# The up map's activation parts in one 512-column product, added up by ACT and DVE

## The edit

In the up map a chunk's high weights now meet `xa[:, c, :, 0:SEQ]`, the high part and the low part of the activation, in one product of 2x256 columns; it writes the 512 columns of a bank. The low weights' product adds to the first 256 of them. ACT copies the second side to SBUF, DVE adds the first side to it, DVE takes relu and square in one instruction, and ACT and DVE cut the result into its two parts. The buffers that hold the tokens for the w_out map, the memory output map and the ffn's down map get a row stride of TOK = 272 instead of 256 (`xm`, `xf` in place of `xb`). At the start TensorE runs 18 and 16 transposes of the identity into a side bank, the second half of the memory's turning is put between the two tiles of the first pair, the first weight block is loaded in two parts, and ACT loads its table ahead of the first copy.

```diff
+        xm = over("xm", [P, DC, 2, TOK])
+        xf = over("xf", [P, FF_CH, 2, TOK])
...
+                if k == 0:
+                    sp.dma_start(narrow(b)[:, 0:4], kvv[:, 0:4, 0:256]).then_inc(first_in, 16)
+                    mem_part(1)
+                    sp.dma_start(narrow(b)[:, 4:8], kvv[:, 4:8, 0:256]).then_inc(loaded[b % RAW], 32)
...
@@ pair
+                            if opens and u == 1 and between is not None:
+                                between()
-                            o = tile_ps(ts + u, n)
+                            o = tile_ps(ts + u, 2 * SEQ if wide else n)
...
+                                if wide:
+                                    nc.tensor.matmul(o.rearrange("p (a n) -> p a n", a=2), hi, xa[:, c, :, 0:SEQ], start=opens and ci == 0, stop=False)
+                                    ins = nc.tensor.matmul(o[:, 0:SEQ], lo, x_hi, start=False, stop=closes and ci == 3)
+                                    continue
                                 nc.tensor.matmul(o, hi, x_hi, start=opens and ci == 0, stop=False)
                                 nc.tensor.matmul(o, hi, x_lo, start=False, stop=False)
                                 ins = nc.tensor.matmul(o, lo, x_hi, start=False, stop=closes and ci == 3)
...
@@ tensor, start
+            def spin(n, key):
+                for _ in range(n):
+                    nc.tensor.transpose(step_bank(key)[:, 0:P], ident[:], ident[:])
...
-            for s in range(4):
+            spin(18, ("memT", 0))
+            for s in range(2):
                 mem_turn(s)
+            spin(16, ("memT", 2))
+            def turn_second():
+                for s in range(2, 4):
+                    mem_turn(s)
...
-            straight(ph["kvk"], 0, 2, from_xb, SEQ, ready=mem_chunk)
+            pair(f.b0, 0, f.t0, 0, from_xb, SEQ, ready=mem_chunk, between=turn_second)
+            straight(f, 1, 1, from_xb, SEQ)
...
-            groups(ph["out"], held(xb), POOL_FIRST, ready_mix)
+            groups(ph["out"], held(xm), POOL_FIRST, ready_mix)
...
@@ mlp_up
-                    pair(..., from_xa(SEQ), SEQ)
+                    pair(..., from_xa(SEQ), SEQ, wide=True)
...
-            kept = held(xb, O_MEM)
+            kept = held(xf, O_MEM)
...
-                    group(..., held(xb), FF_FOURS,
+                    group(..., held(xf), FF_FOURS,
...
@@ scalar
             act.wait_ge(consts, 3)
+            load_sqrt()
...
@@ scalar, ev_up
-                        wait_tile_taken(act, ts + u - 2, td)
-                        nc.scalar.activation(rt[:, u], tile_ps(ts + u, SEQ), ACT.Relu).then_inc(act_half, 1)
+                        copy(rt[:, u], ps[:, (ts + u) % BANKS, SEQ:2 * SEQ]).then_inc(up_half, 1)
                     for u in range(2):
-                        act.wait_ge(act_half, n + HALVES["mlp"])
-                        nc.scalar.activation(xh[..., 0, 0:SEQ], rt[:, u:u + 1, :], ACT.Square).then_inc(xb_hi, 1)
+                        act.wait_ge(up_squared, n)
+                        copy(xh[..., 0, 0:SEQ], ut[:, u:u + 1, :]).then_inc(xb_hi, 1)
...
@@ vector, ev_up
-                        dve.wait_ge(act_half, n + HALVES["mlp"])
-                        free(V.tensor_tensor(ut[:, u], rt[:, u], rt[:, u], ALU.mult), ts + u)
+                        dve.wait_ge(up_half, g * 16 + i * 4 + (t + u + 1))
+                        add_halves(ut[:, u], ts + u, rt[:, u])
                     for u in range(2):
                         wait_tile_taken(dve, ts + u, td)
+                        V.scalar_tensor_tensor(out=ut[:, u], in0=ut[:, u], scalar=0.0, in1=ut[:, u], op0=ALU.max, op1=ALU.mult).then_inc(up_squared, 1)
+                    for u in range(2):
                         dve.wait_ge(xb_hi, g * 16 + i * 4 + (XB["mlp"] + t + u + 1))
                         V.tensor_tensor(xh[..., 1, 0:SEQ], ut[:, u:u + 1, :], xh[..., 0, 0:SEQ].bitcast(F32), ALU.subtract).then_inc(xb_lo, 1)
+            def add_halves(dst, ts, src):
+                free(V.tensor_tensor(dst, tile_ps(ts, SEQ), src, ALU.add), ts)
```

More of the change, by code:

```diff
@@ L253, in program @@
         m2 = reg(2048, 2, SEQ)
-        lng, ln_rows = reg(11264, D), reg(13312, D)
-        qx = reg(15360, H_MEM, SEQ)
-        O_MEM = 17
+        lng, ln_rows = reg(12032, D), reg(14080, D)
+        qx = reg(10880, H_MEM, SEQ)
+        O_MEM = 16
         sq8 = st[:, 0:8].rearrange("p (a b) -> p a b", a=2)
@@ L279, in program @@
         consts = sem("consts")
+        first_in = sem("first_in")
         mem_in = [sem(f"mem_in{s}") for s in range(4)]
@@ L297, in program @@
         act_half = sem("act_half")
+        up_half, up_squared = sem("up_half"), sem("up_squared")
         xb_hi, xb_lo = sem("xb_hi"), sem("xb_lo")
@@ L330, in program @@
         DIAG = {"nf": 0, "l0": 1, "l1": 2, "l2": 3}
-        HALVES = {"r": 0, "mlp": 8, "ffn": 72}
+        HALVES = {"r": 0, "ffn": 8}
         TURNED = {"xT": 0, "n2T": 16, "nfT": 24, "l0T": 32, "l1T": 40}
@@ L432, in _ @@
             b = ph["kvk"].b0
-            for k, before in enumerate(((0,), (1, 2), (3,), ())):
+            for k, before in enumerate(((0,), (2,), (3,), ())):
                 for s in before:
@@ L436, in _ @@
                 q, kb = k // 2, k % 2
-                load(b + k, 0, [(narrow(b + k), kvv[:, 8 * kb:8 * kb + 8, 256 * q:256 * q + 256])])
+                if k == 0:
+                    sp.dma_start(narrow(b)[:, 0:4], kvv[:, 0:4, 0:256]).then_inc(first_in, 16)
+                    mem_part(1)
+                    sp.dma_start(narrow(b)[:, 4:8], kvv[:, 4:8, 0:256]).then_inc(loaded[b % RAW], 32)
+                else:
+                    load(b + k, 0, [(narrow(b + k), kvv[:, 8 * kb:8 * kb + 8, 256 * q:256 * q + 256])])
             for s in range(2):
@@ L625, in open_tile, with pair @@
                     pe.wait_ge(bank_free[t % BANKS], td + t // BANKS)
-            def pair(bs, bd, ts, td, rhs, n, blocks=EIGHTS, ready=None, one=False):
+            def pair(bs, bd, ts, td, rhs, n, blocks=EIGHTS, ready=None, one=False, between=None, wide=False):
                 for bi, chunks in enumerate(blocks):
@@ L799, in _ @@
             side[0] = tokens()
-            straight(ph["kvk"], 0, 2, from_xb, SEQ, ready=mem_chunk)
+            f = ph["kvk"]
+            pair(f.b0, 0, f.t0, 0, from_xb, SEQ, ready=mem_chunk, between=turn_second)
+            straight(f, 1, 1, from_xb, SEQ)
             group(ph["kvv"].b0, 0, ph["kvv"].t0, 0, held(xb))
@@ L962, in mlp_up @@
                 for q in range(2):
-                    pair(f.b0 + 2 * q, g * 32 + i * 4, f.t0 + 2 * q, g * 6 + i, from_xa(SEQ), SEQ)
+                    pair(f.b0 + 2 * q, g * 32 + i * 4, f.t0 + 2 * q, g * 6 + i, from_xa(SEQ), SEQ, wide=True)
             def mlp_down(g, i):
@@ L978, in _ @@
             side[0] = n2_side()
-            straight(f, 0, 2, from_xa(SEQ), SEQ, ready=turned("n2T"))
+            for q in range(2):
+                pair(f.b0 + 2 * q, 0, f.t0 + 2 * q, 0, from_xa(SEQ), SEQ, ready=turned("n2T") if q == 0 else None, wide=True)
             finish()
-            run(f, 2, 6, from_xa(SEQ), SEQ)
+            with pe.Fori(1, 4) as i:
+                mlp_up(0, i)
             mlp_down(0, 0)
@@ L1250, in ffn_down @@
                 for q in range(1 if g == 1 and i == 1 else 2):
-                    group(fb + 44 + 6 * q, g * 68 + i * 12, ft + 44 + 2 * q, g * 13 + i, held(xb), FF_FOURS,
+                    group(fb + 44 + 6 * q, g * 68 + i * 12, ft + 44 + 2 * q, g * 13 + i, held(xf), FF_FOURS,
                           ready=hidden if q == 0 and i == 0 else None, seed=2 * i + q if g == 0 else None)
@@ L1279, in _ @@
                     ffn_down(g, i)
-            p0, t0, lhs = 2 * (fb + 68 + 44 + 18), ft + 52 + 44 + 6, held(xb)
+            p0, t0, lhs = 2 * (fb + 68 + 44 + 18), ft + 52 + 44 + 6, held(xf)
             pieces = [c[m:m + len(c) // 2] for c in FF_FOURS for m in (0, len(c) // 2)]
@@ L1347, in cut @@
                     n = PIECE // 2 if isinstance(pd, int) and bs in ONE_TILE else PIECE
-                act.wait_ge(loaded[bs % RAW], pd * 4 + 32 * (bs // RAW + 1))
+                if ps_ == 0 and isinstance(pd, int):
+                    act.wait_ge(first_in, 16)
+                else:
+                    act.wait_ge(loaded[bs % RAW], pd * 4 + 32 * (bs // RAW + 1))
                 if not (isinstance(pd, int) and ps_ + pd < CUT):
@@ L1474, in tokens_side @@
                     take(("vec", t), lambda b: copy(vec[:, 96 * t:96 * t + w], b[:, 0:w]))
-                load_sqrt()
                 act.wait_ge(meta_in, 16)
@@ L1582, in pool_side @@
                         act.wait_ge(step_done, steps[("pool", j)] + 1)
-                        copy(xb[:, 8 + j, 0, :], step_bank(("pool", j))[:, 0:SEQ], scale=vec[:, V_PS + j:V_PS + j + 1]).then_inc(pool_hi, 1)
+                        copy(xm[:, 8 + j, 0, 0:SEQ], step_bank(("pool", j))[:, 0:SEQ], scale=vec[:, V_PS + j:V_PS + j + 1]).then_inc(pool_hi, 1)
             def ev_r(ts, td, t, i):
@@ L1595, in _ @@
```

(30 more changed lines are left out.)

## The program it belongs to

```python
SEQ, D_MODEL, D_FF = 256, 2048, 8192
h = h + mixed @ w_out
z = rmsnorm(h, norm2_w) @ mlp_w1                 # up: 256x2048 by 2048x8192
h = h + jnp.square(jax.nn.relu(z)) @ mlp_w2      # down: 256x8192 by 8192x2048
# second block: mixer, memory attention (k, v = split(mem @ w_kv_mem)), swiglu, layer norms
```

## The kernel as it stood

| | before |
|---|---|
| time, median of 3 runs | 2653.31 us (2651.44 to 2653.71) |
| profiled execution | 2652.97 us |
| its span | 2650.9 us |
| PE busy | 2625.2 us, 99% of the span, 17918 matmuls |
| DVE busy | 1564.7 us, 59% |
| ACT busy | 1180.3 us, 45% |
| granted TensorE clock, mean | 0.998 |
| chain that ended last | PE 96%, DVE 2%, ACT 1% |

### Its profile

How to read it: one execution, slowest core, us unless ns; L and a number is a source line. 1 busy time by engine, 2 the same in 40 slices (tenths; PEclk the granted TensorE clock), 3 DMA queues, 4 the chain that set the end, 5 groups by cost and what they waited for, 6 DMA issues and landing times.

```text
span 2650.9 us, 45379 instructions
## 1 busy us (share of the span) xinstructions
PE 2625.2 (99%) x17918; PEld 2426.3 (92%) x17918; DVE 1564.7 (59%) x2139; ACT 1180.3 (45%) x1549; POOL 28.6 (1%) x65
## 2 busy tenths in 40 slices
PE   8999999999999999999999999999999999999998
PEld 7999889889899898898999999988999988999986
DVE  5544755555555555555644566666966654666655
ACT  5543444434444344444444454445544433444442
POOL 1000000000000000000000000000000000000000
PEclk9999999999999999999999999999999999999999
DMA  7664556566566555564434555565576655766653
GB/s 248 177 179 119 172 175 189 186 187 184 191 187 191 188 179 190 173 211 139 147 127 144 158 191 182 182 207 160 155 195 178 174 187 189 185 176 179 190 183 119
DMA packets 467811, 468.78 MB, mean 177 GB/s; under 512 B 9278, under 2 KB 384174, under 8 KB 466894
## 3 DMA queue, kind: packets, MB, share of 16 engines
q1 hardware_dynamic: 465632, 459.31, 57.0%
q0 software_dynamic: 2064, 7.82, 0.9%
HBM read 464.93 MB, written 2.10 MB: 176 GB/s over the span
## 4 chain that ended last, share of the span: by engine, by line
PE 96%; DVE 2%; ACT 1%; issue 0%; DMA 0%; SPq 0%; DVEq 0%; ACTq 0%
PE ps L645 19%; PE ps L647 19%; PE ps L646 19%; PE ps L676 11%; PE ps L675 11%; PE ps L674 11%; PE ps L1039 1%; DVE w_lo L1945 1%; PE ps L1098 1%; PE ps L1092 1%; PE ps L735 0%; DMA region<-in_mem 0%; PE ps L1063 0%; PE ps L1130 0%; PE ps L1134 0%
## 5 line engine op out<-in xcount | busy, mean ns | idle before, releaser
L1945 DVE TENSOR_TENSOR w_lo<-raw,w_hi 128x1024 fp32r<-128x1024 f32 (+1 forms) x876 | 1052.8, 1210 | 858.5 <-ACT w_hi L1337 855.5
L1337 ACT ACTIVATE w_hi<-raw 128x1024 fp32r<-128x1024 f32 (+1 forms) x876 | 910.1, 1046 | 1011.8 <-PE ps L647 527.6
L645 PE MATMUL ps<-xa,w_hi 128*128 128x256 f32 (+2 forms) x4032 | 1151.6, 286 | 1.4 <-DVE w_lo L1945 1.4
L647 PE MATMUL ps<-xa,w_lo 128*128 128x256 f32 (+2 forms) x4032 | 1139.3, 283 | 0.0
L646 PE MATMUL ps<-xa,w_hi 128*128 128x256 f32 (+2 forms) x4032 | 1135.8, 282 | 0.0
L645 PEld LDWEIGHTS ps<-xa,w_hi 128*128 128x128 f32 x4032 | 760.1, 189 | 12.3 <-issue 9.5
L646 PEld LDWEIGHTS ps<-xa,w_hi 128*128 128x128 f32 x4032 | 763.8, 189 | 1.5 <-issue 0.5
L647 PEld LDWEIGHTS ps<-xa,w_lo 128*128 128x128 f32 x4032 | 761.9, 189 | 0.0
L674 PE MATMUL ps<-w_hi,xb 128*128 128x512 f32 x532 | 211.1, 397 | 0.2 <-DVE xb L2607 0.2
L676 PE MATMUL ps<-w_hi,xb 128*128 128x512 f32 x532 | 209.9, 395 | 0.0
L675 PE MATMUL ps<-w_lo,xb 128*128 128x512 f32 x532 | 209.8, 394 | 0.0
(11 more groups left out here) (318 smaller groups left out, 2024.0 us busy)
## 6 DMA issues: line engine op xcount, KB each, us to landing
raw<-in_mlp_w SPq DMA_DIRECT2D x128, 1024.0 KB
raw<-in_w_in SPq DMA_DIRECT2D x106, 1024.0 KB
raw<-in_w_ffn_in SPq DMA_DIRECT2D x176, 512.0 KB
raw<-in_w_ffn_out SPq DMA_DIRECT2D x40, 1024.0 KB
raw<-in_w_out SPq DMA_DIRECT2D x32, 1024.0 KB
raw<-in_w_kv_mem SPq DMA_DIRECT2D x8, 1024.0 KB
raw<-in_w_o_dsa SPq DMA_DIRECT2D x8, 1024.0 KB
raw<-in_w_o_moba SPq DMA_DIRECT2D x8, 1024.0 KB
```

The costliest lines, as they stand in the source:

```text
L645: nc.tensor.matmul(o, hi, x_hi, start=opens and ci == 0, stop=False)
L647: ins = nc.tensor.matmul(o, lo, x_hi, start=False, stop=closes and ci == 3)
L1337: return nc.scalar.activation(dst, src, ACT.Copy, **kw)
L1945: V.tensor_tensor(w_lo[:, ps_ % CUT, 0:n], raw[:, bs % RAW, n * half:n * half + n], w_hi[:, ps_ % CUT, 0:n].bitcast(F32), ALU.subtract).th ...
```

## Expected

The prediction took TensorE, busy 99% of the span, to bound the kernel. Gains of 7 us (up map), 4 us (row stride) and 2 us (start) summed to 13 us, so 2640 us, range 2629 to 2648.

## Measured

About level: a run takes 0.36% less time than it did.

The changed kernel takes 2642.93 us (median of 7 runs, 2642.52 to 2643.85) against 2653.31 us (7 runs, 2650.81 to 2653.71): 10.4 us less, ratio 0.9964, 95% interval 0.9955 to 0.9974.

A forecast was written before the change was run, and what follows sets the result against it.

The forecast's parts named there:

- 7 us in the up map: Mlp up map: removing 1,024 weight loads and matmuls but no columns saves about 6 to 7 ns each, 7 us in all.
- 4 us from the new row stride: Broad products: token buffers with xh's stride save 2 to 3 ns a matmul, 3 to 5 us, counted as 4.
- 2 us at the start: Start: table load (1.28 us) off the first evacuation's path and 15 first products at the faster clock give 2 us together.
- two steps of 256 columns cost 236 ns and one of 512 costs 230: Matmul steps from up map (118 ns each) and down map (230 ns), the basis for 6 to 7 ns saved each.
- its way to a slower time: Up map: two runs of 256 stream worse by 25 ns on 1,024 products, about 2673 us; slower by over 0.2%: chance 0.04.
- The longer hand-over between ACT and DVE: Up map evacuation: perhaps 1.5 us more per pair of tiles on ACT, none of it expected on TensorE's path.
- two durations, 394 and 392 ns: Broad products' durations from xb (394 ns) and xh (392), read as a possible effect of the row stride.
- count of 1,630: About 1,630 broad-product matmuls were each to gain 2 to 3 ns from the new stride.
- the first weights' arrival may set the start: Start: the reason given for counting only 2 us together from the earlier table load and the warming transposes.

## Looking back

### Why the prediction came out right as a whole, and which of its terms were off

The prediction was 2640 us in a range of 2629 to 2648, as a sum of three gains: 7 us in the up map, 4 us from the new row stride, 2 us at the start. Measured were 2642.93 us. The direction and the mechanism of the main term held. Each of the three terms was too large, 8.7 us together instead of 13, and by luck a fourth one, 1.5 us of clock that the prediction does not have, brought the time nearer to it. Gains of a stretch are told here as the difference between the starts of the same weight cut in two traces.

**The main cause: 1,024 matmuls fewer in the up map, 4.9 us of the 10.4.** The change takes away weight loads and matmuls but no columns, so it can only save what a matmul costs beyond its columns. With the wide product cut back into two products of 256 columns and all else kept, the kernel took 2648.66 us and the mlp lost its whole gain (0.01 us was left of 4.88). With the up map alone changed in the old kernel, which then took 2647.21 us, the mlp gained 4.89 us. TensorE is busy 99% of the time, so this goes straight into the time. The Trainium skill, "TensorE: Matmul & The Clock Gate", section "Back-to-back issue gap", gives an isolated matmul at the full clock N / 2.4 + 2.5 ns; by that rule 1,024 matmuls fewer would save 2.6 us, an estimate. The matmuls here are not isolated but a stream with a weight load before each, and the measurement is nearly twice that.

**The size of that term was off: 7 us predicted, 4.9 measured.** The step was "two steps of 256 columns cost 236 ns and one of 512 costs 230". The 230 ns were those of the down map, whose 512 columns are one run in memory. The new operand is two runs of 256, 272 apart. Its product takes 232.3 ns from its start to the next start, mean over the 1,024. When the same product read one run of 512, the mlp gained 6.73 us, nearly the predicted 7 (2640.83 us in one execution; other columns were read, so the values differ too). Thus the second run costs about 1.8 ns a product, as far as one trace shows it. The prediction had this as its way to a slower time, with 25 ns a product; the mechanism is there, a fourteenth of the size.

**The longer hand-over between ACT and DVE costs nothing**, as predicted. With the up map's products and evacuation as before, the mlp gained the same 0.01 us as with the split product and the new evacuation. ACT waits 1 us for DVE in every pair of tiles, but cuts two pieces in a row afterwards and is waiting for TensorE again 4.5 us after it began to read the bank.

**The row stride: 4 us predicted, 3.3 measured** (0.95 at the w_out map, 2.32 in the last stretch, which has the ffn's down maps). The reading rested on two durations, 394 and 392 ns, of which only the sign was safe. Packing the buffers again to a stride of 256 took the gain away (to 0.00 and -0.37 us), so the stride is the cause; the buffers' start addresses stayed. It is worth 0.95 us over the w_out map's 384 matmuls, 2.5 ns each, and 2.3 us over the 1,056 of the ffn's down maps, 2.2 ns each. The prediction's count of 1,630 was too high by 96 products that still read `xb`, and another 96, of the memory output map, gained nothing with the new stride: 72 of them lie in one stretch, which took 19.34 us before and 19.33 after. Why not, is open too. Why TensorE reads stationary tokens at a stride of 272 more quickly than at 256, no run here tells.

**The start: 2 us predicted, 0.5 measured.** The first product does begin 1.7 us earlier (9.99 us instead of 11.73), and at the higher clock. The prediction added only that the first weights' arrival may set the start, and took 2 us. TensorE kept its lead past the first weights: the cut for which ACT waits for TensorE at 48.67 us in the kernel before starts at 47.20 in the kernel after, 1.47 us earlier. By the next such cut (53.04 and 52.50 us) the lead is 0.54, and it stays so up to 293 us. In between TensorE waits 0.89 us for the normalized tokens `xa`, which it did not do in the kernel before:

```profile
48.52 0.20 PE L816 MATMUL ps<-ident,region 16*128 16x16 f32 x1 [0.89 <-DVE xa L2128]
```

DVE makes these tokens at the same time in both kernels, 47.89 us in the one after and 47.84 in the one before:

```profile
47.89 1.30 DVE L2128 SCALAR_TENSOR_TENSOR xa<-ps,vec,xa 128x272 fp32r<-128x272 f32 x3
```

```profile
47.84 1.30 DVE L2090 SCALAR_TENSOR_TENSOR xa<-ps,vec,xa 128x272 fp32r<-128x272 f32 x3
```

They come no earlier because ACT squares the input behind a cut that waits for a weight transfer in the kernel after, until 32.30 us:

```profile
24.70 1.06 ACT L1369 ACTIVATE w_hi<-raw 128x1024 fp32r<-128x1024 f32 x1 [1.70 <-DMA raw<-in_w_kv_mem]
...
32.30 2.01 ACT L1369 ACTIVATE w_hi<-raw 128x1024 fp32r<-128x1024 f32 x2 [2.90 <-DMA raw<-in_w_kv_mem]
34.21 1.90 ACT L1516 ACTIVATE region<-ht 128x2048 f32<-128x2048 f32 x1
```

In the kernel before, ACT was busy until then, and the same cut began at the same time, 32.26 us:

```profile
32.26 1.99 ACT L1337 ACTIVATE w_hi<-raw 128x1024 fp32r<-128x1024 f32 x2
```

So the step that failed is that an earlier first product would move all that follows: the path of the tokens through ACT and DVE did not move. With the old start put back into the changed kernel 0.55 us were lost. The traces spread about that: at 293 us the five with the new start are 0.54 to 0.81 us ahead of the kernel before, and the other two with the old one -0.01 us (clock up at 15.2 us) and 0.42 us (at 13.3 us, where the kernel before had 15.1).

**The term that was missing: 1.5 us of clock, which no single part of the change brings.** Near 1830 us TensorE waits for other engines, once for 1.8 us. In the traced execution of the kernel before, the granted clock then fell to its lower level (1.2 GHz) for 3.4 us, 0.9 us after that wait ended; in that of the kernel after it stayed at 2.4 GHz, and the difference is 1.54 us. It fell in five of eight traces: those of the kernel before, of the product split in two, of the old up map put back, of the up map alone changed and of the old start put back. The last two have the wide product, the middle ones the new stride and the new start, so none of these by itself holds the clock. No trace has the whole change and the fall, so that the whole makes the fall rarer is not excluded. The products and waits there are the same in all; what differs is when they come. The traced executions with the fall that were timed among others of their kernel lie in the upper part of its times (2652.97 us of 2650.81 to 2653.71; 2649.06 of 2647.21 to 2649.06; 2648.89 of 2647.07 to 2649.22; 2648.15 of 2646.66 to 2648.15), and those without it in the lower (2642.83 of 2642.52 to 2643.85; 2646.32 of 2646.22 to 2648.08). This fits the two groups of the kernel before. Its 38 further executions agree: the mean granted clock is 0.998 in all 20 that took over 2652 us and 0.999 in 15 of the 18 below 2651.5. But the groups are 2.4 us apart and the fall costs 1.5, so something else, such as the start's 0.4 us, must divide them too. No trace of one of its faster executions was taken, and that the timing of the stretch alone decides was not tested directly. The Trainium skill says, on the same page, section "What's actually happening", of the window over which activity is watched, that "it's **free-running** — it doesn't reset when your kernel starts"; these traces agree, in that the same start, with its first product at 11.7 us both times, had its clock rise at different times (15.1 us in the kernel before, 13.3 us with the up map alone changed).

So of the 10.2 us between the two spans 8.7 lie where the change acts: 4.9 + 3.3 + 0.5. The lowest times, 2642.52 and 2650.81 us, are 8.3 us apart.

### What to carry to other kernels

Merging two matmuls that share a weight load saves a few nanoseconds each when the columns stay the same: take the step between starts from a stretch of each size, and from one whose operand lies in memory as the new one will. Before crediting 1 or 2 us to a change in a kernel of this length, line up the same instruction in both traces and see in which stretch the time was gained; a stretch that the change didn't touch may have given it. An earlier first product is worth only what the other engines' paths leave of it: follow the lead from one weight cut to the next until it shrinks, and see what TensorE waits for there.

### What the runs showed of the hardware that was not expected

- A 512-column fp32r product whose operand is two runs of 256 columns steps at 232.3 ns; from one run it steps at 230.9 ns, and the 256-column product behind it at 117.5 instead of 117.8 ns (one trace of the latter).
- In the w_out map and the ffn's down maps, with stationary tokens read from buffers of row stride 256, 512-column products stepped 2.2 to 2.5 ns more slowly than with stride 272; undoing the stride alone took this gain away. The memory output map's products gained nothing (19.34 and 19.33 us for 72 of them).
- Behind the same wait of 1.8 us the clock fell to 1.2 GHz for 3.4 us in five of eight traces and stayed at 2.4 GHz in three, at 1.2 to 1.5 us a fall. Each trace is of another kernel; that executions of one kernel differ so is inferred from its two groups of times and their mean clocks.
